# Two transformer blocks on one Trainium2 core: the four memory tiles turned two and two, and the memory's square sum one tile later

**Trace summary.** One profiled execution on the slowest core, in us unless ns is written; L12 is line 12 of the kernel. 1 busy time (PEld: TensorE's weight loads), 2 busy tenths in 40 slices (PEclk: granted clock), 3 DMA queues, 4 the chain that ended last, 5 costly groups with the idle time before them and its releaser, 6 DMA issues.

```text
span 1744.4 us, 20224 instructions
## 1 busy us (share of the span) xinstructions
PE 1692.4 (97%) x7819; PEld 1338.3 (77%) x7819; DVE 938.5 (54%) x1632; ACT 694.4 (40%) x1211; POOL 219.1 (13%) x171
## 2 busy tenths in 40 slices
PE   8989999999999999999999999999999999999998
PEld 5658788667888878887788777766887888887887
DVE  5465566454463333347655778855543655556334
ACT  4243344753323322234554666652333422223224
POOL 3253100002000000002000255521101100000000
PEclk9999999999999999999999999999999999999998
DMA  7243202122333222232221111124221233232221
GB/s 205 69 137 113 81 25 74 54 96 92 116 97 97 97 97 97 97 97 77 81 73 49 37 61 61 60 73 149 92 73 35 87 97 98 97 98 97 94 97 49
DMA packets 122368, 151.60 MB, mean 87 GB/s; under 512 B 8827, under 2 KB 110609, under 8 KB 121890
## 3 DMA queue, kind: packets, MB, share of 16 engines
q1 hardware_dynamic: 119986, 140.19, 25.2%
q0 software_dynamic: 2288, 10.12, 1.7%
HBM read 144.31 MB, written 6.00 MB: 86 GB/s over the span
## 4 chain that ended last, share of the span: by engine, by line
PE 87%; DVE 6%; ACT 2%; issue 2%; DMA 1%; POOL 1%; SPq 0%; DVEq 0%; ACTq 0%; POOLq 0%
PE bank L2002 49%; PE bank L2036 16%; PE bank L1264 2%; PE bank L2261 2%; PE bank L2381 2%; PE bank L2258 1%; PE bank L1215 1%; PE bank L2353 1%; PE bank L777 1%; PE bank L1127 1%; PE bank L1698 1%; PE bank L1132 1%; DMA ring<-in_w_in 1%; PE bank L2136 1%; PE bank L1244 1%
## 5 line engine op out<-in xcount | busy, mean ns | idle before, releaser
L2002 PE MATMUL bank<-act_high,w_high 128*128 128x512 f32 x1360 | 548.9, 404 | 8.0 <-DVE w_low L670 2.2
L2002 PE MATMUL bank<-act_high,w_low 128*128 128x512 f32 x1360 | 530.9, 390 | 0.0
L2002 PE MATMUL bank<-act_low,w_high 128*128 128x512 f32 x1360 | 530.2, 390 | 0.0
L646 ACT ACTIVATE w_high<-ring 128x1024 fp32r<-128x1024 f32 x222 | 234.4, 1057 | 672.2 <-PE bank L2002 457.6
L670 DVE TENSOR_TENSOR w_low<-ring,w_high 128x1024 fp32r<-128x1024 f32 x203 | 255.8, 1261 | 220.7 <-ACT w_high L646 220.7
L2002 PEld LDWEIGHTS bank<-act_high,w_high 128*128 128x128 f32 x1360 | 256.0, 188 | 71.8 <-issue 14.7
L2002 PEld LDWEIGHTS bank<-act_high,w_low 128*128 128x128 f32 x1360 | 255.4, 188 | 55.0
L2002 PEld LDWEIGHTS bank<-act_low,w_high 128*128 128x128 f32 x1360 | 256.2, 188 | 52.9 <-issue 4.4
L2036 PE MATMUL bank<-act_high,w_high 128*128 128x512 f32 x416 | 162.1, 390 | 2.4 <-DVE arena L3317 1.2
L2036 PE MATMUL bank<-act_high,w_low 128*128 128x512 f32 x416 | 161.8, 389 | 0.0
L2036 PE MATMUL bank<-act_low,w_high 128*128 128x512 f32 x416 | 161.8, 389 | 0.0
(11 more groups left out here) (374 smaller groups left out, 2148.4 us busy)
## 6 DMA issues: line engine op xcount, KB each, us to landing
ring<-in_ffn_w SPq DMA_DIRECT2D x32, 1024.0 KB, 5.3
ring<-in_w_in SPq DMA_DIRECT2D x28, 1024.0 KB, 5.3
ring<-in_w_up SPq DMA_DIRECT2D x22, 1024.0 KB, 5.1
ring<-in_w_down SPq DMA_DIRECT2D x11, 1024.0 KB, 5.1
ring<-in_w_mem_kv SPq DMA_DIRECT2D x8, 1024.0 KB, 5.6
ring<-in_cmp_w SPq DMA_DIRECT2D x4, 1024.0 KB, 7.8
ring<-in_w_out SPq DMA_DIRECT2D x4, 1024.0 KB, 5.8
ring<-in_w_mix_out SPq DMA_DIRECT2D x4, 1024.0 KB, 5.4
```

Of the source, the lines that this page charges most:

```text
L646: nc.scalar.activation(part(w_high, name), raw_part(name), ACT.Copy).then_inc(w_rounded, 1)
L2002: last = nc.tensor.matmul(b[0:rows, :], w[:, k, 0:rows], a, start=k == 0 and n == 0, stop=k == KT - 1 and n == 2)
```

**Old kernel.**

- median of three runs: 1748.17 us (1744.51 to 1748.57)
- the profiled execution: 1746.18 us
- its span, first to last instruction: 1744.4 us
- mean granted TensorE clock: 0.993
- TensorE busy: 1692.4 us, 97% of the span
- VectorE, ScalarE, POOL busy: 938.5, 694.4, 219.1 us
- TensorE's wait ahead of m3: 4.43 us, 111.5 to 116.0 us into the span

**Computes.**

```python
cols = split_cols(rms_norm(x, norm1_w) @ w_in, IN_SIZES)      # first block
a_b, a_c, a_u = cols[0:3]
y_a = short_conv_mixer(a_b, a_c, a_u, conv_w, conv_b)         # v = c*u; y = conv(v); b*(y + conv_b)
...
mem_n = rms_norm_2(mem, norm_mem_kv)                          # second block; mem is an input
k, v = jnp.split(mem_n @ w_kv, 2, axis=-1)
```

**Change tried.** The turned memory is filled in two halves: m0 and m1 where all four stood, m2 and m3 after the tile a_u0. The plan follows, so banks are given out in another order: m0 0, m1 1, a_u0 2, m2 3, m3 0, a_u1 1, a_b0 2, memss 3. ScalarE copies and squares the second half behind `ahead("a_u0")`. The sum over the partitions (memss) and its factor move behind a_b0. The programs of POOL, SP and VectorE are as before.

```diff
@@ plan
         plan("a_c1", "dve")
-        for i in range(4):
+        for i in range(2):
+            plan(f"m{i}", "act")
+        plan("a_u0", "dve")
+        for i in range(2, 4):
             plan(f"m{i}", "act", "mem", i == 3)
-        plan("a_u0", "dve")
         plan("a_u1", "dve")
+        plan("a_b0", "dve")
         plan("memss", "act")
-        plan("a_b0", "dve")
         plan("a_b1", "dve")
@@ TensorE
-            def turn_memory():
+            def turn_memory(half):
...
-                for i in range(4):
+                for i in (2 * half, 2 * half + 1):
...
             features("a_c1")
-            turn_memory()
+            turn_memory(0)
             turn_query(1)
             norm_sums(eng, "mk0")
             features("a_u0")
+            turn_memory(1)
             turn_query(2)
             norm_sums(eng, "mk1")
             features("a_u1")
             turn_query(3)
+            norm_sums(eng, "mk2")
+            features_and_compress("a_b0", 0, 0)
             b = open_tile(eng, "memss")
             eng.wait_ge(mem_sum, 1)
             nc.tensor.matmul(b[:, 0:256], ones, acc[:, 0:256], start=True, stop=True).then_inc(tile_filled, 1)
-            norm_sums(eng, "mk2")
-            features_and_compress("a_b0", 0, 0)
             norm_sums(eng, "mk3")
             features_and_compress("a_b1", 0, 1)
@@ ScalarE
             ahead(eng, "a_c1")
             normed(eng, "kskw")
-            for i in range(4):
+            for i in range(2):
                 take(f"m{i}", mem_raw_pair(i))
             norm_squares(eng, "mk1")
             norm_factor(eng, "mk0")
-            taken(eng, "m3")
-            for i in range(4):
+            taken(eng, "m1")
+            for i in range(2):
                 nc.scalar.activation(ar(SQT + i), mem_raw_pair(i), ACT.Square).then_inc(mem_sq, 1)
             ahead(eng, "a_u0")
+            for i in range(2, 4):
+                take(f"m{i}", mem_raw_pair(i))
             norm_squares(eng, "mk2")
             norm_factor(eng, "mk1")
+            taken(eng, "m3")
+            for i in range(2, 4):
+                nc.scalar.activation(ar(SQT + i), mem_raw_pair(i), ACT.Square).then_inc(mem_sq, 1)
             ahead(eng, "a_u1")
+            norm_squares(eng, "mk3")
+            norm_factor(eng, "mk2")
+            ahead(eng, "a_b0")
             take("memss", mem_rb, w=256, func=ACT.Ln, scale=1.0 / D, bias=eps_col)
             taken(eng, "memss")
             nc.scalar.activation(mem_rb, mem_rb, ACT.Exp, scale=-0.5).then_inc(mem_factor, 1)
-            norm_squares(eng, "mk3")
-            norm_factor(eng, "mk2")
-            ahead(eng, "a_b0")
```

**Outcome.** The kernel needs nearly the same time, 0.32% more.

The changed kernel is slower: ratio 1.0032 to the kernel before (95% interval 1.0021 to 1.0042), a median of 1753.40 us (1747.19 to 1759.91, 20 runs) against 1747.76 (1742.84 to 1750.56, 20 runs). The time lies in the stated range and on the stated side, 5.6 us instead of 4.3. That is a little beyond the 5.2 us that I had called the least that can be told from no change, so it fell to the case to which I had given 0.31 and not to the likeliest one; the interval, about 3.7 to 7.3 us, has 5.2 inside it.

The account below looks back on a forecast made before the run. TensorE, busy 97% of the span, bounds the kernel. a_b0's start +1.5, clock +2.4 and memss +0.4 make +4.3 us: 1750.5 on the profiled execution, 1752.5 on the median, forecast 1751.5 between, range 1746 to 1757.

Parts of the forecast that it names:

- the stated range: Whole kernel: measured time predicted between 1746 and 1757 us, around a forecast of 1751.5 us.
- the case to which I had given 0.31: Whole kernel: slower by more than the 5.2 us that can be told from no change; chance 0.31.
- the likeliest one: Whole kernel: a time within 0.3% (5.2 us) of the kernel before, counted as same; chance 0.66.
- What is removed: TensorE's 4.4 us wait ahead of m3 and its low clock disappear; 6.9 us saved by the end of a_u1.
- the split of 2.42 us: POOL's weight split: 2.42 us alone, 2.85 beside VectorE; 2.85 taken for a_b0's split.
- What is moved: Later a_b load delays ScalarE's rounding, squares, POOL's adds and split; a_b0 starts at 136.4, TensorE waiting nearly 9 us.
- memss: Sum over partitions moved from ahead of a_b0 to behind it, costing its 0.44 us there.
- the clock: TensorE's low clock returns on a_b0 after the longer idle time; loss taken as 2.4 us, lower end 1.5.
- rival 1: At a_b0: most of the saving stays if ScalarE does not wait for a_b's load; -4.5 to -6.1 us, chance 0.04.
- The start: a_b0's first matmul on TensorE: 136.4 instead of 134.94, +1.5 us.
- my upper end: Sum with long adds (a_b0 start +2.5), clock loss 2.4 and memss 0.4: +5.3 us.
- Rival 2: Load of a_b takes 7.9 us, delaying everything from the rounding: +6.9, 1755 us; chance, with contended adds, 0.31.

Follow-up runs that it names:

- The exchange of loads in the kernel before: Kernel before with the load of a_u put ahead of that of mem, nothing else; ratio 0.9966 to the kernel before, median 1742.4 us.
- POOL's order: Changed kernel with POOL's split of a_b0 moved ahead of the adds of m2's and m3's squares; ratio 0.9982 to the kernel before, median 1744.5 us.
- ScalarE's order: Changed kernel with ScalarE copying and squaring m2 and m3 ahead of a_b0's rounding; ratio 0.9959 to the kernel before, median 1740.4 us.
- the landing: Changed kernel with the load of a_u put ahead of that of mem, so a_b lands earlier; ratio 0.9993 to the kernel before, median 1745.9 us.
- keeping TensorE at work: Changed kernel with 30 extra 128x512 matmuls on TensorE in the wait ahead of a_b0; ratio 0.9994 to the kernel before, median 1747.4 us.
- memss alone: Kernel before with only memss and its factor one tile later, the four memory tiles together; ratio 0.9993 to the kernel before, median 1746.6 us.
- one run of six executions: Changed kernel with a_b0's 24 projection matmuls before its 32 small compression matmuls, not interleaved; ratio 1.0051 to the kernel before, median 1753.6 us.

**Why the prediction was right, and where it was off.**

*What is removed* was right. The old wait and its low clock are gone and a_u1 ends 7.0 us earlier; 6.9 was forecast. The exchange of loads in the kernel before shows the chain behind that wait as it was read, from the load of a_u to a_c1's bank; only that the 4.48 us of norm_apply q1 are for the most part POOL's splits beside it was not seen. For the same reason the split of 2.42 us that I called "alone" was not alone; the sum took 2.85, and 2.78 came.

*What is moved* was right in its order and nearly in its sizes. With 1.23 us added: issue of a_b 119.20 (forecast 119.3), rounding 124.43 (124.6), third square 128.11 (128.5), fifth add 128.86 (129.2), four adds 4.03 us (4.4), a_b0's start 135.78 (136.4). The adds took 1.01 us each, between the row's mean of 0.95 and the long kind. The first add ran beside a VectorE instruction that reads a bank (L2888 of the changed kernel) and took 0.73 us, the second beside one with two inputs in SBUF (L2890) and took 1.23; the third took 0.79 beside L2893, again with two such inputs, which in turn took 1.09 us and not its 0.75. So the sentence of the Trainium skill (GPSIMD Engine Reference, Key points) points the right way; the price that I had worked out by it, 5.4 us for the four, was not reached. Each link was cut by a run: POOL's order, ScalarE's order and the landing each move the wait by 5 us or more.

*memss* takes 0.51 us behind a_b0 (146.36 to 146.87; forecast 0.44), too little to be told in the times.

*The term that was mis-sized is the clock*: "the nearest long wait cost 2.4 us ... I take 2.4". Against the 9.11 us of a_b0 at full clock, the four traces of the changed kernel lost 2.70, 2.63, 7.68 and 5.62 us there, 4.7 in the mean, and keeping TensorE at work gave 6.0 us back by the medians. I took the one case of the old wait for a price, and set the same 2.4 as the upper bound. For the old wait it holds in the second trace that has it (memss alone, 28.49 us from m3 to the norm ahead of a_b1 against 28.44); behind the new one it is one draw out of several. The profiled execution of after, a lucky draw, would have confirmed it. I also priced the short wait of rival 1 without any loss of clock; waits of 1.56 and 2.55 us were followed by 12.30 and 13.91 us for a_b0, a loss of 3.2 and 4.8, one of 1.20 us by none.

The start, which I had 1.5 us later than before, is 0.8 to 1.2 later, measured from the first transposes (25.71, 26.07, 25.70 and 25.67 us against 24.87), 0.9 in the mean, so one error hid a part of the other. The whole sum is read at the norm ahead of a_b1: it stands 34.34 us behind the first transposes in the kernel before (144.41 - 110.07) and 38.03, 38.33, 43.00 and 40.92 in the four traces, 3.7, 4.0, 8.7 and 6.6 later. That is 5.7 in the mean, where 4.3 was forecast; two traces lie below the forecast and two, by the clock, beyond my upper end of 5.3. That 5.7 is near the 5.6 of the medians is in part luck: the four executions took 1750.4 us in the mean, 3.0 less than the median of the twenty.

The Trainium skill (TensorE: Matmul & The Clock Gate, in Part 1) says that the number of matmuls at the lower clock at a kernel's start varies from run to run of the same kernel. The four traces show the like behind a wait amid the kernel: with the same 7.66 us, a_b0 lost between 2.63 and 7.68 us.

*Rival 2* named the landing of a_b and the contended adds for a time beyond 5.2 us. The side came, and a size (5.6 us) not far from its 6.9, but not by its mechanism: the landing, 5.2 us behind the issue, did not move, and the adds took 4.03 us and not 5.4; the clock did it.

What stays open is why the low clock lasts 6 us in one execution and over 16 in another; the four traces exclude the wait's length, and one run of six executions speaks against the mix of matmuls in a_b0.

**What to carry to other kernels.**

Before moving half of a producer's work behind a point in a program, follow each queue that the second half passes: here a rounding that waits for a load, an adder that waits for the last square, and a weight split behind the adder turned a wait of 4.4 us into one of 7.7 with every engine doing the same work. When a wait is taken away, move the consumers' early steps ahead of the next long wait in the same program; the very same split of the work, with squares and factor ahead of the rounding, gained 0.5%. Price any new idle time of TensorE at its length plus a clock loss that varies from run to run, and take that loss from several traces.

**What was unexpected.**

Nearly the whole spread of the times goes with the clock: over the 20 runs of the changed kernel the mean granted clock falls from 0.995 at 1747.19 us to 0.988 at 1759.91, and span times clock is the same within 0.6 us (standard deviation) around 1736.1. Thirty useless matmuls in a wait made the kernel 6 us faster. And a VectorE instruction with two inputs in SBUF that began during a split of POOL ended only half a us behind it: the rotation's multiply (L2874), 0.69 us with POOL idle (at 118.84), took 2.84 at 134.87 in the first trace of after, beside the split from 134.37 to 137.17. In the kernel before five such instructions between 110 and 154 us ended 0.54 or 0.55 us behind the split beside them, while one that reads a bank (L2880, 130.15) kept its 0.67.

```profile
134.87 2.84 DVE L2874 TENSOR_TENSOR prob<-arena,const_sb 96x512 f32<-96x512 f32 x1
```
